# Expert rounds: next rows turned in the first round, selections one expert per round, last units turned within the block

## The chip, the cores and the metric

One core of a Trainium2 chip runs the whole program; the other cores are idle. The metric is the device time of one execution in microseconds (us). Engines are called PE (TensorE, matrix products), ACT (ScalarE), DVE (VectorE), POOL (GpSimd) and SP (SyncE, which here issues the weight loads).

## The reference

Three transformer blocks on 256 tokens of width 1024, all in fp32. The change touches one part of the second block, the mixture of experts. Its reference, cut to what matters:

```
logits = xt @ router_w                       # 256 x 8
top_val, top_idx = top_k(logits, 2)          # two experts per token
gates = softmax(top_val)
for each expert e, for the tokens that chose it:
    y = (silu(x @ w1[e]) * (x @ w3[e])) @ w2[e]    # 1024 -> 2816 -> 1024
out[token] = sum over its two experts of gate * y
```

## The kernel before

**Arithmetic.** An fp32 product is made of three: each operand is split into a rounded high part and the low rest, and `times` (L275 to L277) issues high x high, low x high and high x low. Tokens are the stationary operand where an expert's first two matrices are applied.

**The stream of weights.** All weights come as one stream of 1 MB chunks (128 x 2048 fp32). SP loads a chunk in two halves of 512 KB into a ring of three slots; the load of chunk n waits until chunk n-3 has been split. ACT makes the high part (`split_high`, L251, it waits for the landing and for PE having used the chunk three before), DVE the low part (`split_low`, L260). Both are written two chunks ahead of PE (`AHEAD`).

**An expert.** For each of 8 experts the tokens are gathered into 128 slots. `gated_pe`, `gated_act` and `gated_dve` are the expert's code on the three engines; their order is written out by hand and each engine works strictly in that order. The 2816 hidden units are handled as 11 pairs of 128 (FG = 11). Two chunks ("up", 24 matmuls of 256 columns each, `up(0)` and `up(1)`) give the units of a pair, one chunk ("down", 12 matmuls of 512 columns, 6 in `down(0)` and 6 in `down(1)`) is w2's share for it. Units of an up chunk go: ACT `activate` (silu, L720), DVE `activate` (product, L753), PE `turn` (a transpose, L677), ACT `parts` (high part, L724), DVE `parts` (low part, L758), and only then `down` can use them. A round of the loop is turn(0), up(0) with turn(1) in its middle, down(0), down(1), up(1). Ahead of it stand two ups, behind it the last pair's turn(0), turn(1), down(0), down(1).

**Beside the experts.** The callback `between` puts three kinds of work between these parts: between(0) behind the first up, between(2) behind the second, between(1) behind the last turns.
- The next expert's rows: POOL fetches them by an indirect DMA (512 KB, L3562), PE transposes them in two groups of four (`turn_rows`, L2754), ACT makes the high part (L2815) and DVE the low part (L2899). The next expert's first up waits for both groups. Group 0 stands in between(0), group 1 in between(1); for expert 0 both stand in between(1), and between(2) holds 28 small products that give the row numbers (`indices`, L2745).
- The selections: DVE makes 16 masks weighted by the gates (`weigh`, L2884), PE transposes them (`turn_weighted`, L2736), ACT sums them into gates per slot (`gates`, L2823), DVE makes 0/1 matrices (`spread`, L2892). Eight masks are made at the end of expert 6 and eight at the start of expert 7; the transposes stand in expert 7's between(0) and between(1), eight each.
- `rows` scales an expert's output by its gates (ACT L2831, DVE L2907); after expert 7 PE adds all up with 64 matmuls (L2799), 8 per expert, where expert e waits for rows(e), and rows(e) for the products of expert e-2.

Banks: `turn_rows` writes the two PSUM banks of the output of expert e+1, which hold expert e-1's output until ACT has copied it away (L2857).

Of the kernel before, what the change touches and what calls it, by code (L numbers as in the profile page):

```python
# [13 lines left out]
P = 128  # L14
# [643 lines left out]
def gated_pe(T, k, flow, x, c0, u, y, between):  # L658
# [28 lines left out]
    def turn_round(i, start=False):  # L687
        turn(0, i)
        up(0, c0 + 2, i, 1)
# [15 lines left out]
    wait_split(T, flow, c0 + 3 * FG - 1)  # L705
    down(0, c0 + 3 * FG - 1, FG - 1)
    return down(1, c0 + 3 * FG - 1, FG - 1, False, True)


def gated_act(A, k, flow, c0, u, split, between):  # L710
# [15 lines left out]
    split(A, k, flow, c0 + AHEAD)  # L726
    activate(0, c0, 0, 0)
    between(0)
    split(A, k, flow, c0 + 1 + AHEAD)
    activate(1, c0 + 1, 0, 0)  # L730
    with k.nc.Fori(0, FG - 1, engines=(ENG.Activation,)) as i:
# [7 lines left out]
    parts(0, FG - 1)  # L739
    parts(1, FG - 1)  # L740
    split(A, k, flow, c0 + 3 * FG - 1 + AHEAD)
    between(1)


def gated_dve(V, k, flow, c0, u, split, between):
# [15 lines left out]
    split(V, k, flow, c0 + AHEAD)  # L761
    activate(0, 0)
    between(0)
    split(V, k, flow, c0 + 1 + AHEAD)
    activate(1, 0)
    between(2)
    with k.nc.Fori(0, FG - 1, engines=(ENG.DVE,)) as i:
# [3 lines left out]
        activate(0, i + 1)  # L771
        split(V, k, flow, c0 + 3 + AHEAD, i)
        split(V, k, flow, c0 + 4 + AHEAD, i)
        activate(1, i + 1)
    parts(0, FG - 1)
    parts(1, FG - 1)
    split(V, k, flow, c0 + 3 * FG - 1 + AHEAD)
    between(1)
# [1938 lines left out]

def moe_pe(T, k, flow, c0, u0, read=None):
# [12 lines left out]
    def turn_weighted(n):  # L2731
        T.e.wait_ge(*T.next(flow.weighted))
        if n:
            T.e.wait_ge(*T.next(flow.spread_made))
        for g in range(8):
            ins = T.e.transpose(ps[:, g // 4, (g % 4) * P:(g % 4 + 1) * P], m.weighted[:, 8 * n + g, :],  # L2736
                                k.const("ident"))
# [32 lines left out]
    for e in range(NEXP):  # L2770
        u = e % 2
# [4 lines left out]
        def between(n):  # L2776
            if n == 0 and e:
                T.e.wait_ge(flow.kept, kept + e)
            late = e == 0 and not T.again
            if n == 2:  # L2780
                if late:
                    indices(1)
            elif e == NEXP - 1:
                turn_weighted(n)
            elif not late:
                turn_rows(e + 1, 2 - 2 * u + n, n)
            elif n == 1:
                turn_rows(e + 1, 2, 0)
                turn_rows(e + 1, 3, 1)
        x = slot_tokens(k, u)  # L2790
        gated_pe(T, k, flow, lambda kt: (x[0][:, kt, :], x[1][:, kt, :]), c0 + e * FFN_CHUNKS, u0 + e,
                 lambda half: ps[:, 2 * u + half, :], between).then_inc(flow.used, 1)
    T.e.wait_ge(*T.next(flow.spread_made))
# [15 lines left out]
def moe_act(A, k, flow, c0, u0, read=None):  # L2809
# [9 lines left out]
    def gates(n):  # L2819

        A.e.wait_ge(*A.next(flow.w_turned))
        for e in range(4):
            ins = A.e.activation(k.work[:, SCR + e * SEQ:SCR + (e + 1) * SEQ],  # L2823
                                 ps[:, e // 2, e % 2 * SEQ:(e % 2 + 1) * SEQ], ACT.Copy,
                                 accum_out=m.gate[:, 4 * n + e:4 * n + e + 1])
        if n:
            A.join()
        A.tell(ins, flow.gates_made)
# [8 lines left out]
    for e in range(NEXP):  # L2837
        u = e % 2
# [1036 lines left out]
```

## Time and profile before

| | us |
|---|---|
| median of 3 executions | 2000.21 |
| lowest, highest | 2000.16, 2003.48 |
| profiled execution | 2001.04 |
| its span, first to last instruction | 1998.7 |
| PE busy | 1884.4 (94%) |
| DVE busy | 1422.7 (71%) |
| ACT busy | 1225.5 (61%) |
| mean granted clock of TensorE | 0.979 |

The page gives one profiled execution. Busy time is a union of instructions; a timeline gives start and duration of each, and in brackets the idle time ahead of it and what ended it. An instruction's duration contains a tail in which the next has begun: matmuls of 256 columns stand 0.12 us apart at full clock though each is shown with 0.28 us. The experts run from 728 us, the first matmul of expert 0, to 1569 us.

### The profile page before, as it was taken

The page shows a single profiled execution, that of the slowest core. Times are in us where ns is not written, and L with a number is a line of the kernel's source. Part 1 is how long each engine was busy: PE and PEld are TensorE (multiplying, and loading weights), DVE is VectorE, ACT ScalarE, POOL GpSimd, SP SyncE. Part 2 cuts the span into 40 slices and gives each one's busy share as a digit, 9 for nine tenths or more (in the row PEclk, how much of TensorE's full clock was granted, in tenths as well). Part 3 has the DMA queues.
Part 4 walks back from the last instruction along what each step waited for, and adds up shares of the span by engine and source line. Part 5 has one row for each costly group of instructions (what it writes and reads, how often), then busy time and mean ns, then how long its engine had stood idle before and what let it go on. Part 6 is the DMA issues. An engine that isn't in the chain of part 4 may idle for free.

```text
span 1998.7 us, 37906 instructions
## 1 busy us (share of the span) xinstructions
PE 1884.4 (94%) x13127; PEld 1712.4 (86%) x13127; DVE 1422.7 (71%) x2202; ACT 1225.5 (61%) x2065; POOL 66.9 (3%) x106
## 2 busy tenths in 40 slices
PE   8989889899999989999999999999999898999997
PEld 7869879799989879898889888989889787779996
DVE  5555566765556759898888888989988676556555
ACT  6536455454446557777777777777777565445443
POOL 2000000000000020000000000000000022200000
PEclk9979999999999989999999999999999999999999
DMA  8526234455555459999999999999989342125552
GB/s 297 168 64 211 95 122 132 143 179 182 185 169 187 161 174 356 329 360 337 345 341 340 352 341 351 340 349 334 349 300 358 123 145 78 62 94 170 189 187 87
DMA packets 129560, 453.91 MB, mean 227 GB/s; under 512 B 15182, under 2 KB 20206, under 8 KB 129216
## 3 DMA queue, kind: packets, MB, share of 16 engines
q1 hardware_dynamic: 119920, 435.74, 62.9%
q10 hardware_dynamic: 8544, 13.30, 2.1%
q0 software_dynamic: 1008, 3.67, 0.5%
q8 instruction: 59, 0.97, 0.2%
q14 instruction: 29, 0.24, 0.0%
HBM read 450.53 MB, written 5.27 MB: 228 GB/s over the span
## 4 chain that ended last, share of the span: by engine, by line
PE 79%; DVE 9%; ACT 5%; DMA 3%; issue 3%; ACTq 0%; DVEq 0%; SPq 0%
PE ps L275 24%; PE ps L276 23%; PE ps L277 23%; DVE low L260 3%; DMA ring<-in_stream 3%; ACT high L251 2%; PE ps L1141 2%; PE ps L1124 1%; DVE xT_low L341 1%; PE ps L677 1%; PE ps L1045 1%; DVE xT_low L2899 1%; PE ps L1152 1%; PE ps L409 1%; PE ps L2799 1%
## 5 line engine op out<-in xcount | busy, mean ns | idle before, releaser
L260 DVE TENSOR_TENSOR low<-ring,high 128x1024 fp32r<-128x1024 f32 x828 | 981.2, 1222 | 250.5 <-ACT high L251 248.2
L251 ACT CAST high<-ring 128x1024 fp32r<-128x1024 f32 x828 | 835.5, 1049 | 172.0 <-PE ps L277 141.2
L275 PE MATMUL ps<-high,xT_high 128*128 128x256 f32 (+1 forms) x2552 | 767.9, 301 | 42.6 <-DVE xT_low L341 16.5
L276 PE MATMUL ps<-low,xT_high 128*128 128x256 f32 (+1 forms) x2552 | 743.4, 291 | 0.0
L277 PE MATMUL ps<-high,xT_low 128*128 128x256 f32 (+1 forms) x2552 | 741.6, 291 | 0.0
L275 PEld LDWEIGHTS ps<-high,xT_high 128*128 128x128 f32 x2552 | 483.1, 189 | 64.1 <-DVE xT_low L2899 16.7
L276 PEld LDWEIGHTS ps<-low,xT_high 128*128 128x128 f32 x2552 | 484.5, 190 | 11.2
L277 PEld LDWEIGHTS ps<-high,xT_low 128*128 128x128 f32 x2552 | 482.5, 189 | 9.6
L275 PE MATMUL ps<-high,smallT_high 128*128 128x512 f32 (+2 forms) x582 | 234.1, 402 | 7.7 <-DVE smallT_low L940 4.8
L276 PE MATMUL ps<-low,smallT_high 128*128 128x512 f32 (+2 forms) x582 | 225.8, 388 | 0.0
L277 PE MATMUL ps<-high,smallT_low 128*128 128x512 f32 (+2 forms) x582 | 225.2, 387 | 0.0
L275 PE MATMUL ps<-xT_high,high 128*128 128x256 f32 x704 | 198.4, 282 | 0.6 <-DVE xT_low L341 0.6
L276 PE MATMUL ps<-xT_low,high 128*128 128x256 f32 x704 | 198.6, 282 | 0.0
L277 PE MATMUL ps<-xT_high,low 128*128 128x256 f32 x704 | 197.6, 281 | 0.0
L275 PEld LDWEIGHTS ps<-high,smallT_high 128*128 128x128 f32 (+1 forms) x582 | 110.6, 190 | 46.6 <-DVE smallT_low L758 25.7
L275 PEld LDWEIGHTS ps<-xT_high,high 128*128 128x128 f32 x704 | 132.2, 188 | 1.9 <-issue 0.9
L276 PEld LDWEIGHTS ps<-xT_low,high 128*128 128x128 f32 x704 | 132.4, 188 | 0.9
L277 PEld LDWEIGHTS ps<-xT_high,low 128*128 128x128 f32 x704 | 133.1, 189 | 0.0
L277 PEld LDWEIGHTS ps<-high,smallT_low 128*128 128x128 f32 (+1 forms) x582 | 110.2, 189 | 24.5
L276 PEld LDWEIGHTS ps<-low,smallT_high 128*128 128x128 f32 (+1 forms) x582 | 110.3, 190 | 15.3
L720 ACT ACTIVATE work<-ps 128x128 f32<-128x128 f32 x176 | 49.0, 279 | 108.7 <-PE ps L277 108.6
L1170 ACT ACTIVATE logit<-logit,small 128x128 f32<-128x128 f32 (+1 forms) x80 | 36.2, 453 | 102.2 <-DVE small L1203 74.7
(355 smaller groups left out, 1472.4 us busy)
## 6 DMA issues: line engine op xcount, KB each, us to landing
ring<-in_stream SPq DMA_DIRECT2D x828, 512.0 KB, 5.5
bias_rows<-bias_line ACTq DMA_DIRECT2D x2, 1536.0 KB, 15.0
wide<-in_wide_rows ACTq DMA_DIRECT2D x5, 512.0 KB, 5.7
work<-bias_rows ACTq DMA_DIRECT2D x2, 1024.0 KB, 13.2
h<-in_x SPq DMA_DIRECT2D x2, 512.0 KB, 4.8
work<-bias_rows ACTq DMA_DIRECT2D x2, 512.0 KB, 7.2
token_rows<-mix ACTq DMA_DIRECT2D x1, 1024.0 KB, 4.6
consts<-in_consts ACTq DMA_DIRECT2D x1, 870.0 KB
```

What stands on the lines that cost most here:

```text
L251: A.e.copy(k.high[:, slot, cols], k.ring[:, slot, cols]).then_inc(flow.high_made, 1)
L260: V.e.tensor_tensor(k.low[:, slot, cols], k.ring[:, slot, cols], k.high[:, slot, cols].bitcast(F32), ALU.subtract).then_inc(flow.split, 1)
L275: T.e.matmul(out, x[0], w[0], start=start, stop=False, **more)
L276: T.e.matmul(out, x[0], w[1], start=False, stop=False, **more)
L277: return T.e.matmul(out, x[1], w[0], start=False, stop=stop, **more)
L341: ins = V.e.scalar_tensor_tensor(low[:, kt, 0:width], k.ps[:, at + b % 4, n * width:(n + 1) * width], g, high[:, kt, 0:width].bitcast(F32) ...
L409: ins = T.e.transpose(k.ps[:, 4 + b, (n * NT + t) * P:(n * NT + t + 1) * P], k.h[:, t, kt * P:(kt + 1) * P], k.const("ident"))
L677: ins = T.e.transpose(ps[:, 6 + f, 0:P], act[:, f, 0, :], ident)
L720: A.e.activation(silu[:, f, 0, :], hidden[:, f, 0, 0, :], ACT.Silu).then_inc(flow.silu, 1)
L1045: ins = T.e.transpose(k.ps[0:width, self.banks[n % nb], at:at + rows], src, k.const("ident", rows)[:, 0:rows])
L1141: ins = T.e.matmul(out, left, a.values(h, b), start=(b == 0), stop=(b == last))
L1170: ins = A.e.activation(L, L, ACT.Exp, bias=nmax[:, s, t:t + 1], accum_out=total[:, s, t:t + 1])
```

## The change

`between` is replaced by `beside(i)`, which is called behind the first up (i = -1) and in every round that is written out, behind up(0) (i = the round's number). Round 0 and round 9 are now written out ahead of and behind a loop over rounds 1 to 8; for experts 0 and 7 all rounds are written out, without a loop.

- Next rows: experts 1 to 6 turn group 0 at i = -1 and group 1 at i = 0. Expert 0 turns them at i = 7 and 8, and has `indices` at i = 0.
- Selections: in expert 7 one expert's two masks, two transposes, one sum and one 0/1 matrix per round (DVE masks in rounds 0 to 7, PE and ACT in 1 to 8, 0/1 matrices in 2 to 9); rows(0) in round 9. The eight masks at the end of expert 6 are gone.
- Last pair: turn(0) moves into the middle of round 9's up(1), its parts ahead of the last `activate`; turn(1) moves between down(0) and down(1).

```diff
-def gated_pe(T, k, flow, x, c0, u, y, between):
+def gated_pe(T, k, flow, x, c0, u, y, beside, unrolled):
...
             if kt == 5 and turned is not None:
-                turn(turned, i)
+                turn(*turned)
...
-    def turn_round(i, start=False):
+    def turn_round(i, start=False, last=False):
         turn(0, i)
-        up(0, c0 + 2, i, 1)
+        up(0, c0 + 2, i, (1, i))
+        if type(i) is int:
+            beside(i)
         wait_split(T, flow, c0 + 3, i)
         down(0, c0 + 3, i, start)
         down(1, c0 + 3, i, start).then_inc(flow.used, 1)
-        up(1, c0 + 4, i)
+        up(1, c0 + 4, i, (0, i + 1) if last else None)
 
     up(0, c0)
-    between(0)
+    beside(-1)
     up(1, c0 + 1)
-    between(2)
     turn_round(0, True)
-    with k.nc.Fori(1, FG - 1, engines=(ENG.PE,)) as i:
-        turn_round(i)
-    turn(0, FG - 1)
+    if unrolled:
+        for i in range(1, FG - 2):
+            turn_round(i)
+    else:
+        with k.nc.Fori(1, FG - 2, engines=(ENG.PE,)) as i:
+            turn_round(i)
+    turn_round(FG - 2, False, True)
+    c = c0 + 3 * FG - 1
+    wait_split(T, flow, c)
+    down(0, c, FG - 1)
     turn(1, FG - 1)
-    between(1)
...
-    return down(1, c0 + 3 * FG - 1, FG - 1, False, True)
+    return down(1, c, FG - 1, False, True)
```

ACT and DVE get the same shape; DVE's round and the selections on PE:

```diff
+    def one_round(i, last=False):
         parts(0, i)
         split(V, k, flow, c0 + 2 + AHEAD, i)
         parts(1, i)
         activate(0, i + 1)
+        if type(i) is int:
+            beside(i)
         split(V, k, flow, c0 + 3 + AHEAD, i)
         split(V, k, flow, c0 + 4 + AHEAD, i)
+        if last:
+            parts(0, i + 1)
         activate(1, i + 1)
...
+        def beside(i):
+            if i == -1 and e:
                 T.e.wait_ge(flow.kept, kept + e)
+            if e == NEXP - 1:
+                if 1 <= i <= NEXP:
+                    turn_weighted(i - 1)
+                return
+            if late and i == 0:
+                indices(1)
+            n = i - ROWS_LATE if late else i + 1
+            if 0 <= n < 2:
                 turn_rows(e + 1, 2 - 2 * u + n, n)
```

**Where the work stands.** DVE at the end of expert 5 and the start of expert 6; L758 is parts, L753 activate, L260 the splits, L2899 the next rows. Before:

```order
650 L758 TENSOR_TENSOR smallT_low<-ps,smallT_high 128x128 x2
651 L260 TENSOR_TENSOR low<-ring,high 128x1024 x2
652 L2899 SCALAR_TENSOR_TENSOR xT_low<-ps,cols,xT_high 128x128 x4
653 L260 TENSOR_TENSOR low<-ring,high 128x1024 x2
654 L753 TENSOR_TENSOR work<-ps,work 128x128
655 L2899 SCALAR_TENSOR_TENSOR xT_low<-ps,cols,xT_high 128x128 x4
656 L260 TENSOR_TENSOR low<-ring,high 128x1024 x2
657 L753 TENSOR_TENSOR work<-ps,work 128x128
```

After, where the same lines are L774, L769, L260 and L2918:

```order
748 L260 TENSOR_TENSOR low<-ring,high 128x1024 x4
749 L774 TENSOR_TENSOR smallT_low<-ps,smallT_high 128x128
750 L769 TENSOR_TENSOR work<-ps,work 128x128
751 L774 TENSOR_TENSOR smallT_low<-ps,smallT_high 128x128
752 L260 TENSOR_TENSOR low<-ring,high 128x1024 x4
753 L769 TENSOR_TENSOR work<-ps,work 128x128
754 L2918 SCALAR_TENSOR_TENSOR xT_low<-ps,cols,xT_high 128x128 x4
755 L260 TENSOR_TENSOR low<-ring,high 128x1024 x2
756 L769 TENSOR_TENSOR work<-ps,work 128x128
757 L774 TENSOR_TENSOR smallT_low<-ps,smallT_high 128x128
```

One L2899 group has left the place between the two experts' splits; the other has stayed behind the next expert's first activate, and a parts step stands ahead of the last activate.

PE at the end of expert 5, before (L677 turn, L2754 next rows):

```order
4312 L700 REGISTER_ALU
4313 L700 COMPARE_AND_BRANCH
4314 L677 MATMUL ps<-consts,work 128x128 x2
4315 L2754 MATMUL ps<-consts,mix 128x128 x4
4316 L275 MATMUL ps<-high,smallT_high 128x512
4317 L276 MATMUL ps<-low,smallT_high 128x512
4318 L277 MATMUL ps<-high,smallT_low 128x512
```

and after:

```order
5123 L275 MATMUL ps<-high,smallT_high 128x512
5124 L276 MATMUL ps<-low,smallT_high 128x512
5125 L277 MATMUL ps<-high,smallT_low 128x512
5126 L677 MATMUL ps<-consts,work 128x128
5127 L275 MATMUL ps<-high,smallT_high 128x512
```

The second turn stands between the halves of the last down chunk, and the next rows are no longer there.

DVE in expert 7, before (L2884 masks, L2892 0/1 matrices, L2907 rows), and after (L2906, L2913):

```order
684 L2884 TENSOR_SCALAR work<-consts,work 128x128 x8
685 L260 TENSOR_TENSOR low<-ring,high 128x1024 x2
686 L753 TENSOR_TENSOR work<-ps,work 128x128
687 L2892 TENSOR_SCALAR spread<-ps 128x512 x2
688 L2884 TENSOR_SCALAR work<-consts,work 128x128 x8
689 L2907 SCALAR_TENSOR_TENSOR xT_low<-proj,small,xT_high 128x8x128
690 L260 TENSOR_TENSOR low<-ring,high 128x1024 x2
```

```order
814 L260 TENSOR_TENSOR low<-ring,high 128x1024 x2
815 L774 TENSOR_TENSOR smallT_low<-ps,smallT_high 128x128
816 L769 TENSOR_TENSOR work<-ps,work 128x128
817 L2906 TENSOR_SCALAR work<-consts,work 128x128 x2
818 L2913 TENSOR_SCALAR spread<-ps 128x256
819 L260 TENSOR_TENSOR low<-ring,high 128x1024 x4
```

What stood in one piece ahead of expert 7's first rounds stands in small pieces, one per round.

## Rows read from the trace of the kernel before

**Rows 1.** The page's head: span, and busy time by engine

```profile
span 1998.7 us, 37906 instructions
...
PE 1884.4 (94%) x13127; PEld 1712.4 (86%) x13127; DVE 1422.7 (71%) x2202; ACT 1225.5 (61%) x2065; POOL 66.9 (3%) x106
```

**Rows 2.** The page's chain that ended last, shares by line

```profile
PE ps L275 24%; PE ps L276 23%; PE ps L277 23%; DVE low L260 3%; DMA ring<-in_stream 3%; ACT high L251 2%; PE ps L1141 2%; PE ps L1124 1%; DVE xT_low L341 1%; PE ps L677 1%; PE ps L1045 1%; DVE xT_low L2899 1%; PE ps L1152 1%; PE ps L409 1%; PE ps L2799 1%
```

**Rows 3.** Timeline of PE: last up of expert 5, turns, expert 6's first up

```profile
1334.83 0.28 PE L275 MATMUL ps<-high,xT_high 128*128 128x256 f32 x1
...
1337.68 0.27 PE L677 MATMUL ps<-consts,work 128*128 128x128 f32 x1
1338.73 0.33 PE L677 MATMUL ps<-consts,work 128*128 128x128 f32 x1 [0.78 <-DVE work L753]
...
1343.79 0.39 PE L275 MATMUL ps<-high,xT_high 128*128 128x256 f32 x1 [1.49 <-DVE xT_low L2899]
```

**Rows 4.** Timeline of DVE, same place

```profile
1336.12 2.36 DVE L260 TENSOR_TENSOR low<-ring,high 128x1024 fp32r<-128x1024 f32 x2 [0.29 <-ACT high L251]
...
1339.39 0.29 DVE L758 TENSOR_TENSOR smallT_low<-ps,smallT_high 128x128 fp32r<-128x128 f32 x1 [0.52 <-ACT smallT_high L724]
```

**Rows 5.** Timeline of ACT, same place

```profile
1335.03 2.00 ACT L251 CAST high<-ring 128x1024 fp32r<-128x1024 f32 x2 [0.65 <-PE ps L277]
...
1339.10 0.27 ACT L724 CAST smallT_high<-ps 128x128 fp32r<-128x128 f32 x1 [0.70 <-PE ps L677]
```

**Rows 6.** Timeline of PE in expert 7: selections, turns of rounds 0 to 2

```profile
1447.66 1.03 PE L2736 MATMUL ps<-consts,work 128*128 128x128 f32 x8
...
1451.39 0.27 PE L677 MATMUL ps<-consts,work 128*128 128x128 f32 x1
...
1457.40 0.48 PE L677 MATMUL ps<-consts,work 128*128 128x128 f32 x1 [3.97 <-DVE work L753]
...
1465.76 0.27 PE L677 MATMUL ps<-consts,work 128*128 128x128 f32 x1
...
1474.59 0.27 PE L677 MATMUL ps<-consts,work 128*128 128x128 f32 x1
```

**Rows 7.** Windows: busy time by engine, granted clock, DMA share, GB/s

```profile
1451.00:1466.00 15.00, 11.03 (x70) 10.19 (x69) 13.48 (x23) 9.01 (x13) 0.00 (x0) 0.89 0.62 207
1466.00:1475.00 9.00, 9.00 (x66) 8.28 (x65) 8.13 (x11) 6.92 (x11) 0.00 (x0) 1.00 0.95 317
```

**Rows 8.** Groups by line, 780 to 1600 us: masks and 0/1 matrices

```profile
L2884 DVE TENSOR_SCALAR work<-consts,work 128x128 f32<-128x128 f32 x16 | 4.3, 340 | 0.0
...
L2892 DVE TENSOR_SCALAR spread<-ps 128x512 fp32r<-128x512 f32 x4 | 2.6, 686 | 1.2 <-ACT work L2823 1.2
```

**Rows 9.** Timeline of PE: expert 7's last up, and the final sums

```profile
1542.24 0.28 PE L275 MATMUL ps<-high,xT_high 128*128 128x256 f32 x1
...
1551.51 0.50 PE L2799 MATMUL ps<-xT_high,spread 128*128 128x512 f32 x1 [1.37 <-DVE spread L2892]
...
1556.23 0.50 PE L2799 MATMUL ps<-xT_high,spread 128*128 128x512 f32 x1 [0.65 <-DVE xT_low L2907]
```

**Rows 10.** Timeline of PE: expert 0's last up, and expert 1's first

```profile
823.61 0.28 PE L275 MATMUL ps<-high,xT_high 128*128 128x256 f32 x1
...
833.61 0.38 PE L275 MATMUL ps<-high,xT_high 128*128 128x256 f32 x1 [2.09 <-DVE xT_low L2899]
```

**Rows 11.** Windows: behind the row numbers of expert 0, and start of expert 1

```profile
737.00:740.00 3.00, 3.00 (x16) 3.00 (x16) 2.04 (x4) 2.15 (x3) 1.68 (x2) 0.51 0.50 183
...
840.00:849.00 9.00, 8.84 (x62) 7.89 (x62) 8.39 (x11) 6.83 (x11) 0.00 (x0) 1.00 0.75 249
```

**Rows 12.** Timeline of PE in expert 2: the longest wait within rounds

```profile
956.74 0.50 PE L275 MATMUL ps<-high,smallT_high 128*128 128x512 f32 x1 [1.89 <-DVE smallT_low L758]
```

**Rows 13.** The chain that ended last, ahead of that wait

```profile
945.75 8.40 DMA ring<-in_stream
```

**Rows 14.** DMA queues in 744:834 (expert 0's loop), the code queue: packets, MB, share

```profile
q8 instruction: 1, 0.02, 0.1%
```

**Rows 15.** The same in 1590:1640, code without a loop

```profile
q8 instruction: 3, 0.05, 0.4%
```

More of the change, by code:

```diff
@@ L735, in gated_act, with gated_dve @@
         activate(0, c0 + 2, i, i + 1)
+        if type(i) is int:
+            beside(i)
         split(A, k, flow, c0 + 3 + AHEAD, i)
         split(A, k, flow, c0 + 4 + AHEAD, i)
+        if last:
+            parts(0, i + 1)
         activate(1, c0 + 4, i, i + 1)
-    parts(0, FG - 1)
+    split(A, k, flow, c0 + AHEAD)
+    activate(0, c0, 0, 0)
+    beside(-1)
+    split(A, k, flow, c0 + 1 + AHEAD)
+    activate(1, c0 + 1, 0, 0)
+    one_round(0)
+    if unrolled:
+        for i in range(1, FG - 2):
+            one_round(i)
+    else:
+        with k.nc.Fori(1, FG - 2, engines=(ENG.Activation,)) as i:
+            one_round(i)
+    one_round(FG - 2, True)
     parts(1, FG - 1)
     split(A, k, flow, c0 + 3 * FG - 1 + AHEAD)
-    between(1)
-def gated_dve(V, k, flow, c0, u, split, between):
+def gated_dve(V, k, flow, c0, u, split, beside, unrolled):
     ps, n = k.ps, P
@@ L759, in parts, with one_round @@
             flow.act_low, 1)
[L761 to L767, printed above, removed]
+    def one_round(i, last=False):
         parts(0, i)
@@ L771, in gated_dve @@
         activate(0, i + 1)
+        if type(i) is int:
+            beside(i)
         split(V, k, flow, c0 + 3 + AHEAD, i)
         split(V, k, flow, c0 + 4 + AHEAD, i)
+        if last:
+            parts(0, i + 1)
         activate(1, i + 1)
-    parts(0, FG - 1)
+    split(V, k, flow, c0 + AHEAD)
+    activate(0, 0)
+    beside(-1)
+    split(V, k, flow, c0 + 1 + AHEAD)
+    activate(1, 0)
+    one_round(0)
+    if unrolled:
+        for i in range(1, FG - 2):
+            one_round(i)
+    else:
+        with k.nc.Fori(1, FG - 2, engines=(ENG.DVE,)) as i:
+            one_round(i)
+    one_round(FG - 2, True)
     parts(1, FG - 1)
     split(V, k, flow, c0 + 3 * FG - 1 + AHEAD)
-    between(1)
 def hidden_of(k):
@@ L2770, in moe_pe @@
     for e in range(NEXP):
-        u = e % 2
+        u, late = e % 2, e == 0 and not T.again
         T.e.wait_ge(*T.next(flow.part_low, 2))
@@ L2837, in moe_act, with beside @@
     for e in range(NEXP):
-        u = e % 2
-        def between(n):
-            if e == 0 and not A.again:
-                if n == 1:
-                    A.next(flow.product)
-                    high(1, 2, 0)
-                    high(1, 3, 1)
+        u, late = e % 2, e == 0 and not A.again
+        def beside(i):
+            if e == NEXP - 1:
+                if 1 <= i <= NEXP:
+                    gates(i - 1)
+                if i == NEXP + 1:
+                    A.e.wait_ge(*A.told(flow.gates_made))
+                    rows(0, m.rows(0))
                 return
-            if e < NEXP - 1:
+            if late and i == 0:
+                A.next(flow.product)
+            n = i - ROWS_LATE if late else i + 1
+            if 0 <= n < 2:
                 high(1 - u, 2 - 2 * u + n, n)
-                return
-            gates(n)
-            if n == 0:
-                A.e.wait_ge(*A.told(flow.gates_made))
-                rows(0, m.rows(0))
-        gated_act(A, k, flow, c0 + e * FFN_CHUNKS, u0 + e, split_high, between)
+        gated_act(A, k, flow, c0 + e * FFN_CHUNKS, u0 + e, split_high, beside, late or e == NEXP - 1)
         if e < NEXP - 1:
```

88 lines of the change are left out of this document (28 added, 60 removed).

## The prediction

> **What bounds the kernel now.** I read the page's head first: PE is busy 94% of the 1998.7 us span [rows 1], so time can be won only where PE waits or works slowly. The chain by line comes next: the three matmul lines carry 70% of it, the load of the ring and the splits a few per cent each [rows 2]. The third view is PE's timeline in the stretch that the change touches, where each idle time in brackets is a candidate. In the experts' part there are three kinds.
>
> First, each expert's end. At the end of expert 5 the last up starts at 1334.83, the second turn waits 0.78 us for DVE's product, and the next expert's first up waits 1.49 us for DVE's low part of the next rows [rows 3]. From last up to next up it is 1343.79 - 1334.83 = 8.96 us. Six ends are alike (those of experts 1 to 6); the end of expert 0 takes 833.61 - 823.61 = 10.00 us, as both groups of next rows are turned there [rows 10].
>
> Second, expert 7's first round. Its second turn waits 3.97 us for DVE, and from there the chip grants half the clock for a while (0.89 in the mean over 15 us). The first round lasts 1465.76 - 1451.39 = 14.37 us, the following one 8.83 [rows 6, 7].
>
> Third, the end of expert 7: 1551.51 - 1542.24 = 9.27 us from its last up to the final sums, with a wait of 1.37 us for the 0/1 matrices, and then a wait of 0.65 us at expert 2's sums [rows 9]; the same wait stands at experts 4 and 6.
>
> **The new end of an expert, step by step.** I place each engine's steps on a clock that starts at the last up (1334.83), with the durations of before.
>
> Up takes 2.85 us to the next turn at 1337.68 [rows 3]; the turn moved into it adds 0.05. PE reaches down(0) at 2.9. But down(0) needs the parts of turn(0), and these stand on DVE behind both halves of a split that starts at 1336.12 and takes 2.36, that is until 3.65 [rows 4]. ACT is done with its casts at 2.2 [rows 5] and is no hindrance. With 0.28 for the low part, down(0) starts at 3.95. So a wait of 1.0 us is new. Down(0) is half a chunk. The whole chunk of 12 and the four next-row transposes fill 1338.89 to 1342.30, where the last wait begins (1343.79 less 1.49); without 0.45 for the transposes (four of eight that take 1.03 [rows 6], less what the tail hides) and 0.15 of tail it is 2.85, half of it 1.4. So turn(1) stands at 5.4; its product was made at about 4.1 and costs no wait now. From a turn to usable parts it is 1338.73 to 1339.68: ACT starts 0.37 later and DVE 0.29 after that and takes 0.29 [rows 3, 4, 5]. Down(1) starts at 6.4 where it could have at 5.45, a second new wait of 0.95. It ends at 7.85, and the next expert's first up follows at once, since its rows have been ready for 80 us.
>
> So 7.85 replaces 8.96: 1.1 less. The four transposes now stand in round 0 and cost their 0.45 there. That leaves 0.65, and six ends give **3.9 us**. Expert 0: 10.00 - 7.85 - 0.9 for its eight transposes, now in rounds 7 and 8, gives **1.25 us**.
>
> What hides the rest? Four high and four low parts more stand in round 0 on ACT and DVE (about 1.1 us each). DVE is busy 8.13 of 9.0 us in a plain stretch [rows 7]. The splits run two chunks, 5.7 us, ahead of PE, and that lead takes a delay of 1.1 us; it is worked off by the 0.9 us of free time per round. Were the cover gone, PE would wait up to 1.1 us in round 0 of six experts: 6.6 us. POOL's indirect DMAs move with the second group (they wait for it), from the old end to about 10 us behind an expert's start; a full expert lies between fetch and use, so only the ring can suffer (below). At the start of expert 0 `indices` moves behind one up. Before, the clock stood at half behind it [rows 11]; three us at half clock cost 1.5. It may fall again or not, and I take no change, with -1.5 to +1.5 as ends.
>
> **Expert 7.** The first round falls from 14.37 to a plain 8.83: 5.5 saved. The eight transposes at 1447.66 go (0.9) and eight pairs enter the rounds at 2/8 of 1.03, about 0.23 each, 1.8 in all. DVE gets two masks (4.3/16 x 2 = 0.54) and one 0/1 matrix (half of 686 ns, 0.34) per round [rows 8]: 0.9 us into 0.9 us of free time, while PE's round grows to 9.05. It just fits, so I take no wait, and bound it by 0.3 us in each of six rounds, 1.8 us. Sum up to the last up: 5.5 + 0.9 - 1.8 = 4.6.
>
> Its end: 7.85 as above, plus 0.8, because rows(0) (ACT, then a DVE step over 1024 columns, as long as a half split) stands in round 9 and holds DVE's splits back; 8.65 replaces 9.27, 0.6 saved. Against this, rows(1) is no longer made during the wait for the 0/1 matrices: the sums of expert 1 now wait for it, then those of 3, 5 and 7, four waits for three. ACT can start rows(1) only behind the last split, so the first of them is about 1.0 and I take 0.8 us more in all. Expert 7 gives 4.6 + 0.6 - 0.8 = **4.4 us**.
>
> **Code and the ring.** Experts 0 and 7 run without a loop. In expert 0's loop PE's code queue fetched one packet of 16 KB in 90 us, in code without a loop three in 50 us [rows 14, 15]. So each unrolled expert fetches some five more and the six others one more each, about 16. They share the DMA engines with the ring, and the ring has little to spare: behind an expert's start the DMA share falls to 0.75 in 840:849 since splits are late and slots stay full [rows 11], and then it has to catch up. Expert 2's longest wait, 1.89 us, is such a case: a half chunk took 8.40 us to land [rows 12, 13]. Bounds for the 16 fetches: 0, as they are 0.26 MB beside the 277 MB of eight experts (33 chunks of 1 MB each); and 16 x 1.89 = 30 us if each brought such a wait. Most of an expert passes without one, so I stay near the lower end and take 0.1 each, **-1.5 us**. A gain from the loop's absence is bounded too: two ups and a down need 2 x 2.85 + 2.85 = 8.55 of a round's 8.83, so at most 0.28 in 16 rounds, 4.5 us; I take 0, as the moved parts still stand behind splits.
>
> The Trainium skill says in "Runtime: NRT & Kernel Launch", section "Instruction fetch mechanics", that code is fetched ahead in sequence and mostly hidden, while a taken branch to a page outside the window makes the engine wait, a reason to unroll. The small number of packets in the loop agrees that a loop's body is kept; no row shows a wait at the branch. By that rule the code term would be 0 and the sum 1.5 us larger.
>
> **Sum.** 3.9 + 1.25 + 4.4 - 1.5 = 8.05 us. The profiled execution took 2001.04, its span 1998.7; so 1993.0 for such an execution, and with the median of 2000.21, 0.83 lower, **1992.2 us**, 0.4% faster.
>
> **Rivals.**
> - *Fewer waits, ring as the bound (chance 0.18).* PE asks for weights at a higher mean rate, the row fetch of 512 KB comes just when the ring catches up, and what the ends save is waited for in rounds 1 to 3 at smallT_low or at a split. For it: rows 11 to 13. Against it: in the new order DVE's splits around an expert's start are spaced more evenly, as only one group of rows stands between them. The ends' 5.15 us would be lost and expert 7 kept: about 1997.3, within 0.2%.
> - *The new waits are as long as the old (0.07).* If DVE's split in the last up starts later than at 1336.12, because of a late landing, both waits grow; at 1.1 us more per end the six ends give nothing. 1996 or so with expert 7 kept.
> - *Slower through code (0.08).* The 16 fetches in straight code hold up the ring's packets or PE itself. Decisive is 0.6 us per fetch: 9.55 us are then gone. At 0.9 each the time is 2000.21 - 9.55 + 14.4 = 2005. For it: the ring runs close to full share in rounds; against it: 0.26 MB is little.
> - *The change does more than I count (0.12).* The start's half clock goes (1.5), loops cost what unrolling gives back (up to 4.5), and ring waits as in expert 2 go as splits are spaced evenly (2 to 3): 1985.
>
> My forecast has the remaining 0.55. A measurement of this kernel can tell about 0.2%, 4 us, from no change; 1996.2 is that border. The forecast's own case reaches from 1988 to 1996 by the bounds above (expert 7's 1.8, the start's 1.5, covers in round 0). For 8 in 10 I reach to the ring's case and near the fourth: 1986.5 to 1998.5. Faster: 0.55 + 0.12 + a third of the first two rivals, 0.75. Slower: 0.07. Within 0.2%: 0.18.
>
> **What would show it.** In the profile after: at the end of an expert two waits near 1.0 and 0.95 us for the low parts of smallT, none for xT_low, and 7.85 us from last up to next up; expert 7's first round under 9.3 us and no half clock near 1457; its rounds 2 to 7 at about 9.05; four waits in the final sums; twelve or so more packets in PE's code queue. The forecast is wrong if rounds 1 to 3 of the experts show new waits for ring or smallT_low, if unrolled rounds without selections (expert 0, 1 to 6) are longer than 8.85, or if expert 7's rounds exceed 9.3.

## The result and the profile after

| us | before | after |
|---|---|---|
| median of 20 executions each | 2003.27 | 1998.57 |
| lowest, highest | 1999.18, 2010.43 | 1995.49, 2007.40 |
| ratio, 95% interval | | 0.9978, 0.9968 to 0.9988 |
| profiled execution, its span | 2001.04, 1998.7 | 2000.64, 1998.3 |
| experts' part in that profile | 841.71 | 839.31 |

The change makes the kernel faster by 0.22% (0.12 to 0.32%), about 4.4 us, where 8 us were forecast. The larger set of executions puts the level of before at 2003.3 instead of 2000.2, so only the ratio is used below. The "experts' part" is read from PE's timeline, from the first matmul of expert 0 (728.00 before, 730.32 after) to the first instruction behind the final sums. It leaves out the rest of the program, whose own variation hides a few us. Each profile is one execution: that of before lies 2.2 us below its median, that of after 2.1 us above, so the two traces show less of a gain than the medians.

The page's head and the chain of after, against [rows 1, 2]:

```profile
span 1998.3 us, 37140 instructions
...
PE 1886.2 (94%) x13127; PEld 1715.8 (86%) x13127; DVE 1418.8 (71%) x2206; ACT 1224.8 (61%) x2065; POOL 67.9 (3%) x106
...
q8 instruction: 70, 1.15, 0.2%
...
PE ps L275 21%; PE ps L276 20%; PE ps L277 20%; DMA ring<-in_stream 8%; DVE low L260 7%; ACT high L251 3%; PE ps L1167 2%; PE ps L1150 1%; DVE xT_low L341 1%; PE ps L1071 1%; PE ps L677 1%; ACT xT_high L329 1%; PE ps L409 1%; DVE xT_low L2918 1%; PE ps L1178 1%
```

The busy times are nearly those of before. What moved is the chain: the ring's load went from 3% to 8%, the low splits from 3% to 7%, the matmuls from 70% to 61%. More of the chain passes through the weights.

PE's timeline at the end of expert 5 in after, the place of [rows 3]:

```profile
1338.21 0.27 PE L677 MATMUL ps<-consts,work 128*128 128x128 f32 x1
...
1340.59 0.47 PE L275 MATMUL ps<-high,smallT_high 128*128 128x512 f32 x1 [1.03 <-DVE smallT_low L774]
...
1342.06 0.27 PE L677 MATMUL ps<-consts,work 128*128 128x128 f32 x1
...
1343.01 0.51 PE L275 MATMUL ps<-high,smallT_high 128*128 128x512 f32 x1 [0.68 <-DVE smallT_low L774]
```

Here stand the two forecast waits, and none for xT_low. The last up starts at 1336.43, the next expert's first at 1344.52: 8.09 us. The same stretch takes 7.98 in the kernel with lighter loads below, so about 0.1 us of this end comes with the full loads and 0.13 was missing from the forecast 7.85.

ACT's timeline at the same place, against [rows 5]:

```profile
1342.37 0.27 ACT L729 CAST smallT_high<-ps 128x128 fp32r<-128x128 f32 x1 [2.50 <-PE ps L677]
1342.53 2.00 ACT L251 CAST high<-ring 128x1024 fp32r<-128x1024 f32 x2
```

ACT stands idle for 2.50 us in front of the parts of turn(1), with the next split behind it in order.

Expert 7's first rounds in after, PE's timeline and the window, against [rows 6, 7]:

```profile
1454.10 0.27 PE L677 MATMUL ps<-consts,work 128*128 128x128 f32 x1
...
1462.85 0.27 PE L677 MATMUL ps<-consts,work 128*128 128x128 f32 x1
...
1465.92 0.38 PE L2766 MATMUL ps<-consts,work 128*128 128x128 f32 x2
...
1471.81 0.27 PE L677 MATMUL ps<-consts,work 128*128 128x128 f32 x1
```

```profile
1448.00:1463.00 15.00, 15.00 (x115) 14.26 (x114) 13.87 (x18) 12.39 (x17) 0.00 (x0) 1.00 0.84 287
```

The first round takes 8.75 instead of 14.37 us, PE is busy throughout, and the granted clock is 1.00 where it was 0.89. A round with a pair of selections takes 8.96. The final sums have their four waits, against three [rows 9]:

```profile
1553.43 0.50 PE L2826 MATMUL ps<-xT_high,spread 128*128 128x512 f32 x1 [0.68 <-DVE xT_low L2926]
...
1558.14 0.50 PE L2826 MATMUL ps<-xT_high,spread 128*128 128x512 f32 x1 [0.66 <-DVE xT_low L2926]
...
1562.84 0.50 PE L2826 MATMUL ps<-xT_high,spread 128*128 128x512 f32 x1 [0.64 <-DVE xT_low L2926]
...
1567.52 0.50 PE L2826 MATMUL ps<-xT_high,spread 128*128 128x512 f32 x1 [0.60 <-DVE xT_low L2926]
```

So the planned savings are there, yet the experts' part is only 2.4 us shorter. Most of the rest is given back within rounds. PE's idle time within rounds (each bracket in its timeline from the start of an expert's round 1 to its last pair's turns) adds up to 3.2 us in before and 8.2 in after. (The expectations below say 3.3 and 7.2; the 7.2 leaves out two waits of 0.59 and 0.49 us in the last rounds of experts 0 and 4.) Expert 6, which had none, has 2.3: from its timeline and its chain

```profile
1371.88 0.33 PE L677 MATMUL ps<-consts,work 128*128 128x128 f32 x1 [0.91 <-DVE work L769]
...
1375.43 0.50 PE L275 MATMUL ps<-high,smallT_high 128*128 128x512 f32 x1 [0.75 <-DVE smallT_low L774]
```

```profile
1364.40 8.44 DMA ring<-in_stream
```

with again a half chunk that takes 8.4 us to land, as in [rows 13]. The waits of ACT for the ring, 736 to 1545 us, of before and of after:

```profile
ACT high L251 <- DMA ring<-in_stream: 22.1, 48, 1.9
```

```profile
ACT high L251 <- DMA ring<-in_stream: 48.8, 113, 1.9
```

They have more than doubled in these two executions. By experts, from first up to next first up, the change shows as this: experts 0 to 6 together take 716.70 us in before and 718.11 in after, so their gain is gone; expert 7, up to the final sums, takes 106.81 and 102.29.

### The profile page after: what moved, and what is told of

Same layout as the page of the kernel before. It is cut to its first block, busy times and chain, and to the rows that moved or that the text cites. A ratio compares the mean times of both kernels' runs of the same rounds, so it can differ in the third digit from the quotient of the medians.

```text
span 1998.3 us, 37140 instructions
## 1 busy us (share of the span) xinstructions
PE 1886.2 (94%) x13127; PEld 1715.8 (86%) x13127; DVE 1418.8 (71%) x2206; ACT 1224.8 (61%) x2065; POOL 67.9 (3%) x106
## 4 chain that ended last, share of the span: by engine, by line
PE 70%; DVE 12%; DMA 8%; ACT 6%; issue 2%; DVEq 0%; SPq 0%; ACTq 0%
PE ps L275 21%; PE ps L276 20%; PE ps L277 20%; DMA ring<-in_stream 8%; DVE low L260 7%; ACT high L251 3%; PE ps L1167 2%; PE ps L1150 1%; DVE xT_low L341 1%; PE ps L1071 1%; PE ps L677 1%; ACT xT_high L329 1%; PE ps L409 1%; DVE xT_low L2918 1%; PE ps L1178 1%
## 5 line engine op out<-in xcount | busy, mean ns | idle before, releaser
L260 DVE TENSOR_TENSOR low<-ring,high 128x1024 fp32r<-128x1024 f32 x828 | 982.6, 1222 | 252.5 <-ACT high L251 247.6
L251 ACT CAST high<-ring 128x1024 fp32r<-128x1024 f32 x828 | 838.7, 1051 | 189.6 <-PE ps L277 134.8
L276 PEld LDWEIGHTS ps<-low,smallT_high 128*128 128x128 f32 (+1 forms) x582 | 110.9, 190 | 16.1
```

The costliest lines, as they stand in the source:

```text
L251: A.e.copy(k.high[:, slot, cols], k.ring[:, slot, cols]).then_inc(flow.high_made, 1)
L260: V.e.tensor_tensor(k.low[:, slot, cols], k.ring[:, slot, cols], k.high[:, slot, cols].bitcast(F32), ALU.subtract).then_inc(flow.split, 1)
L276: T.e.matmul(out, x[0], w[1], start=False, stop=False, **more)
```

## The experiments

The theory is that the ring, not an engine, took the gain back. The rivals are the moved row fetch, the code without loops, splits held back behind the last turns, and new waits of PE's own.

**Lighter loads, before and after.** Both kernels with three quarters of each half chunk in the experts (and from the fourth chunk of expert 0 on); the rest of a slot keeps older weights, and the products are made with these. The number of instructions on the engines is unchanged, and a quarter of the weights is left out.

```diff
-            cols = slice(half * HALF, (half + 1) * HALF)
+            cols = slice(half * HALF, (half + 1) * HALF - (HALF // 4 if light else 0))
...
-    stream_part(k, k.main, 0, part, 0)
+    stream_part(k, k.main, 0, k.moe_at + RING, 0)
+    stream_part(k, k.main, k.moe_at + RING, k.moe_at + MOE_CHUNKS, 0, True)
+    stream_part(k, k.main, k.moe_at + MOE_CHUNKS, part, 0)
```

> The kernel before, but each half chunk of the experts' weights is loaded only to three quarters, so that the ring is never short; the rest of the slot keeps older weights, so the experts compute with partly wrong weights, in the same number of instructions. Theory (the ring took back what the change saved at the ends): the 3.3 us of waits within rounds that the trace of before shows in experts 2 to 4 go, nothing else: 3 to 5 us below before, waits of ACT for the ring near 0. Rival (the change is worth little whatever the ring does): same here.

> The changed kernel with the same lighter loads. Theory (ring): the 7.2 us of waits within rounds go, and the experts' part, first matmul of expert 0 to the end of the final sums, becomes 8 to 10 us shorter than that of before_light, as my sum without its code term said (9.55). Rival (the ends' saving is eaten by DVE's and ACT's longer round 0, by code fetches or by PE's own new waits): the difference stays at 2 to 5 us, as with full loads.

before_light: 0.9964 (0.9949 to 0.9978) of before, experts' part 837.40 us. after_light: 0.9900 (0.9874 to 0.9926), experts' part 825.25. The medians, 1998.64 and 1985.93, stand 12.7 us apart, the experts' parts 12.15. PE's idle time within rounds is 0.0 us in both, and ACT's waits for the ring are 0.8 and 1.7 us. By experts, 0 to 6 take 712.21 and 705.51 us and expert 7 takes 107.05 and 100.83: without the ring's waits the gain of experts 0 to 6 is there, 6.7 us. Three windows over 850 to 1140 us, of before, of after and of after_light:

```profile
850.00:1140.00 290.00, 280.37 (x1951) 254.61 (x1950) 254.65 (x336) 223.01 (x337) 2.80 (x3) 1.00 0.96 347
```

```profile
850.00:1140.00 290.00, 281.12 (x1959) 256.13 (x1958) 252.83 (x333) 221.29 (x334) 2.21 (x2) 1.00 0.96 348
```

```profile
850.00:1140.00 290.00, 284.82 (x1995) 260.54 (x1994) 255.88 (x336) 221.78 (x340) 2.21 (x2) 1.00 0.77 266
```

With full loads the DMA share is 0.96 in both before and after (347 and 348 GB/s). So the ring costs the kernel before 7 us by the ratio (4.3 in the experts' parts of the two profiles), and the changed one about 15 (0.9978 less 0.9900 is 0.78%, 15.6 us; 14.1 by the profiles). With their intervals these are 7 give or take 3 and 15.6 give or take 6. The change without the ring's limit is worth 12 us, more than the 9.55 of my sum. A rival within this test is that fewer bytes make the engines themselves faster; in this window DVE's low splits average 1221 ns in after and in after_light, and ACT's high parts 1052 and 1051 ns, so it falls. The executions of before on this chip spread over 16 us (1999.2 to 2015.3), those of before_light over 5 (1996.7 to 2001.5). That spread is not all waiting: the mean granted clock of those of before runs from 0.980 down to 0.972, the long ones having the lower clock (0.972 in the one of 2015.28), against 0.979 to 0.975 for before_light.

**How near the limit is the rate?** after_94 loads 15/16 of each half chunk, and is otherwise after_light.

> The changed kernel with 15/16 of each half chunk loaded within the experts (weights partly stale). If the ring's rate is barely short (PE asks for 105 MB per 300 us against what 16 queues bring), 6% fewer bytes take most of the waits within rounds away: from 7.2 us to under 2.5, and most of the 14 us between after (839.31) and after_light (825.25) for the experts' part. Rival (the waits come from late issue behind late splits, not from the rate): a quarter of the effect of after_light or less, 836 us or more.

0.9933 (0.9908 to 0.9958), experts' part 829.04 us, idle within rounds 2.2. Six per cent fewer bytes recover 10.3 of the 14.1 us by the profiles, but that execution is the shortest of four, 4.9 us below their median; by the ratios it is 9.0 of 15.6. So more than half of the loss goes with a small part of the bytes. That PE asks for a rate just above what arrives fits this, but is not shown by itself. The window 850 to 1140 us and ACT's waits for the ring in after_94:

```profile
850.00:1140.00 290.00, 284.33 (x1991) 259.83 (x1989) 255.44 (x338) 223.46 (x341) 2.21 (x2) 1.00 0.92 328
```

```profile
ACT high L251 <- DMA ring<-in_stream: 12.2, 29, 1.1
```

**The row fetch in the middle of an expert.**

```diff
             G.e.wait_ge(flow.product, turn * (3 * NEXP + 3) + 3 + 2 * (e - 2))
+            if turn == 0 and e > 3:
+                G.e.wait_ge(flow.used, k.moe_at + (e - 3) * FFN_CHUNKS + 18)
```

> The changed kernel, but the fetches of rows for experts 4 to 7 wait until PE has used 18 chunks of the expert that runs, so that they do not fall into the first rounds. Theory that the moved fetch is what starves the ring: the waits within rounds of experts 1 to 4 (0.44, 1.47, 1.12, 1.46 us in the trace of after) fall to under 0.3 each and 3 to 4 us are won against after. Rival (the ring is short on its own, by late splits and its rate): they stay within 1 us of after in sum; expert 6, which has no fetch, keeps waits like its 2.3 us.

0.9983 (0.9967 to 1.0000), experts' part 842.05 us, idle within rounds 10.0. Nothing is won: the fetch's place among the first rounds is not the cause. The waits of experts 1 to 4 add up to 7.7 us against 4.8 in after, so the rival's "within 1 us" missed too, in the direction of a loss. Where it falls it costs something (rounds of 10.5 and 10.4 us in the middle of experts 1 and 2).

**Experts 0 and 7 without a loop, in the kernel before.**

```diff
+    if unrolled:
+        for i in range(1, FG - 1):
+            turn_round(i)
+    else:
+        with k.nc.Fori(1, FG - 1, engines=(ENG.PE,)) as i:
+            turn_round(i)
```

> The kernel before; only experts 0 and 7 are written out without a loop on the three engines, in the same order of work. Theory (code fetch is nearly free; my term was 0.1 us per packet): some 10 more packets in PE's code queue, rounds of experts 0 and 7 at 8.8 us as in the loop, within 1.5 us of before. Rival (straight code slows the ring or PE): at 0.6 us per packet 6 us slower, with waits in the rounds of experts 0 and 7, which had none.

1.0006 (0.9992 to 1.0020); 67 packets in the code queue against 59. By the whole time, no change, though the interval reaches 4 us, so that the 1.5 us of my term are not excluded. In the trace rounds without a loop take 8.73 us where the ring is in time, looped ones 8.81 to 8.84, but expert 7 has rounds of 9.1 and 9.7 too. The profiled execution is a long one (2007.40): its experts' part is 845.93, 4.2 us over before, and ACT waits for the ring 103 times:

```profile
ACT high L251 <- DMA ring<-in_stream: 41.9, 103, 1.6
```

That is nearly as much as in after, in the order of work of before. So the doubling of these waits from before to after, read above from one execution each, could be a difference between executions or come with the straight code; it doesn't show by itself what the change does. The weight of the argument lies on the timed light kernels.

**The last pair as before.** Only the change's last block is undone: both turns behind the last up, parts behind the last activate, then the whole down chunk.

```diff
-        up(1, c0 + 4, i, (0, i + 1) if last else None)
+        up(1, c0 + 4, i)
...
+    turn(0, FG - 1)
+    turn(1, FG - 1)
     wait_split(T, flow, c)
     down(0, c, FG - 1)
-    turn(1, FG - 1)
```

> The changed kernel, but the last pair is turned as before: turn(0) and turn(1) both behind the last up, parts behind the last activate, then the whole down chunk. From the timeline of before: turn(1) waits 0.8, the parts are ready when down(1) comes, so the end takes 2.85 + 1.2 + 2.9 = 6.95 us from last up to next up against 7.75 to 7.85 in after, with one wait of 0.8 us instead of two of 1.0 and 0.7. If the ends decide: 5 to 6 us faster than after. If the ring decides: the ends are shorter by 0.8 each, waits within rounds grow by nearly as much, and the time stays within 2 us of after.

> The kernel undo_last (last pair turned as before) with the experts' loads at three quarters, as in after_light. It gives what the place of the last turns costs PE itself, without the ring. From the ends, 6.95 against 7.75 us, seven times: the experts' part is 5 to 7 us shorter than the 825.25 of after_light, near 819.5. If it is so, the rest of the 13.7 us between after and undo_last at full loads (839.31 and 825.61) is the ring's. Rival (turn order matters only through the ring): within 1 us of 825.25.

undo_last: 0.9925 (0.9900 to 0.9950), median 1991.15 us, the experts' part 825.61. It is faster than both kernels: 15 us below before, and its interval lies wholly below that of after. Against after it is 10.6 us by the ratios, twice the 5 to 6 us expected. The end in its timeline (last up at 1325.88, next expert at 1333.01, 7.13 us) has one wait:

```profile
1328.71 0.27 PE L677 MATMUL ps<-consts,work 128*128 128x128 f32 x1
1329.84 0.33 PE L677 MATMUL ps<-consts,work 128*128 128x128 f32 x1 [0.86 <-DVE work L769]
```

undo_last_light: 0.9876 (0.9852 to 0.9901), experts' part 817.26 us against 825.25. So the place of the last turns costs PE 8.0 us by itself: 0.85 in each of the ends of experts 1 to 6 (7.98 against 7.13), 1.27 and 0.85 at those of experts 0 and 7, and 0.7 in the final sums. The remaining 5.7 of the 13.7 us between after and undo_last in the profiles come with the ring (idle within rounds 5.1 against 8.2), as far as one profile of each can tell.

**The same block alone, on the kernel before.** Turn(0) goes into the last up and turn(1) behind down(0), the next rows follow it; ACT and DVE as in the change.

```diff
-    turn(0, FG - 1)
-    turn(1, FG - 1)
-    between(1)
+    turn_round(FG - 2, False, True)
     wait_split(T, flow, c0 + 3 * FG - 1)
     down(0, c0 + 3 * FG - 1, FG - 1)
+    turn(1, FG - 1)
+    between(1)
```

> The kernel before with the last block's change alone: turn(0) in the last up, parts ahead of the last activate, turn(1) behind down(0), and the next rows (or the selections) behind that turn as they stood behind it before. Theory: a loss by itself. Down(0) waits 1.0 us, and the next rows' parts come 1.3 us later on ACT and DVE, so that from last up to next up it takes about 10.3 us instead of 8.96: 8 to 10 us slower than before, more if the ring suffers. Rival (the move is a gain or neutral, and what was lost lies elsewhere): within 2 us of before or faster.

1.0133 (1.0112 to 1.0153), 27 us slower; experts' part 870.77. The direction was right, the size three times too small. The end of expert 5 (from 1353.91 to 1364.63) takes 10.7 us, 0.4 more than worked out:

```profile
1358.15 0.48 PE L275 MATMUL ps<-high,smallT_high 128*128 128x512 f32 x1 [1.13 <-DVE smallT_low L766]
...
1364.63 0.39 PE L275 MATMUL ps<-high,xT_high 128*128 128x256 f32 x1 [2.39 <-DVE xT_low L2915]
```

The eight ends are 15.8 us longer than those of before, among them a 3.4 us wait at the end of expert 0. The experts' part is 29.1 us longer, and what I had left out is the clock. At the start of expert 2, behind a wait of 2.39 us at 943.54, the granted clock is 0.50; in before it is 1.00 at that place:

```profile
944.00:947.00 3.00, 3.00 (x17) 3.00 (x16) 2.29 (x2) 0.84 (x1) 0.00 (x0) 0.50 0.89 307
```

```profile
934.80:938.80 4.00, 4.00 (x34) 4.00 (x35) 2.65 (x3) 2.14 (x5) 0.00 (x0) 1.00 1.01 393
```

Added up over windows of 2.5 us, before loses 3.4 us of its experts' part to two such stretches (near 738 and 1457), last_only 17.1 to ten. The eight new ones stand at 838, 943, 968, 1053, 1253, 1461, 1469 and 1581, each behind a wait of 1.8 to 3.4 us. They are worth 13.7 us, an estimate from the clock in these windows. It does not fall behind every such wait: at 1156.46 and 1364.63 PE had waited 2.38 and 2.39 us, and the clock stayed at 1.00. Ends and clock together make 29.5 us. Rounds of 8.9 to 9.0 us in experts 1, 3, 5 and 7, where before had 8.8, are longer at full clock; they and smaller differences nearly cancel, and why those rounds are longer stays open.

**Is it the split held behind turn(1)?** ACT splits first, DVE puts half of the split ahead of the parts.

```diff
+    split(A, k, flow, c0 + 3 * FG - 1 + AHEAD)
     parts(1, FG - 1)
-    split(A, k, flow, c0 + 3 * FG - 1 + AHEAD)
...
+    split(V, k, flow, c0 + 3 * FG - 1 + AHEAD, 0, (0,))
     parts(1, FG - 1)
-    split(V, k, flow, c0 + 3 * FG - 1 + AHEAD)
+    split(V, k, flow, c0 + 3 * FG - 1 + AHEAD, 0, (1,))
```

> The changed kernel; only the last step of an expert is reordered: ACT splits the next chunk ahead of the parts of turn(1), DVE one half of it ahead and one behind. PE's own order and its two waits per end stay as in after. In the trace of after ACT stands idle 2.50 us at each end with that split behind it. Theory (the last block starves the ring, because the splits that free its slots stand behind turn(1)): ends as long as in after or 0.2 us longer, waits within rounds fall from 7.2 to under 4.5 us, the kernel is 3 to 6 us faster than after. Rival (only PE's two waits matter, ring waits come from chance and rate): within 1.5 us of after.

0.9973 (0.9955 to 0.9991), experts' part 838.30 us, idle within rounds 6.3. The split does stand earlier (ACT's cast at 1239.35 runs during the wait), but the kernel is as fast as after within 1 us, and the 3 to 6 us did not come. The held split is not what took the gain. A small effect isn't excluded: the waits within rounds are 1.8 us shorter than in after, the ends of experts 2 to 4 about 0.6 us longer, and behind a wait of 1.87 us in expert 7's end this execution ran at half clock from about 1546 to 1553 (0.50 in 1548 to 1552), some 3.4 us that the profile of after doesn't have.

**Removing the first of the two waits.** In after, turn(0) three eighths of an up earlier, and its parts between the halves of the split.

```diff
-            if kt == 5 and turned is not None:
+            if kt == (2 if turned is not None and turned[0] == 0 else 5) and turned is not None:
...
-        split(V, k, flow, c0 + 4 + AHEAD, i)
+        split(V, k, flow, c0 + 4 + AHEAD, i, (0,) if last else (0, 1))
         if last:
             parts(0, i + 1)
+            split(V, k, flow, c0 + 4 + AHEAD, i, (1,))
```

> The changed kernel, last block kept (turn(1) behind down(0)), but its first wait removed: turn(0) stands three eighths earlier in the last up, and ACT and DVE make its parts between the two halves of the split instead of behind both. Theory of the ends: the wait of 1.0 us ahead of down(0) goes (0 to 0.2 left), that of down(1) grows to at most 1.0; the end takes 6.7 to 7.0 us as in undo_last, and the kernel is 5 to 10 us faster than after. Rival: the end is shorter, but waits within rounds grow as much, within 2 us of after.

0.9934 (0.9908 to 0.9960), median 1989.56 us, experts' part 828.11: as fast as undo_last, from the other side. One wait is left at an end:

```profile
1331.52 0.27 PE L677 MATMUL ps<-consts,work 128*128 128x128 f32 x1
1332.47 0.50 PE L275 MATMUL ps<-high,smallT_high 128*128 128x512 f32 x1 [0.68 <-DVE smallT_low L775]
```

The ends of experts 1 to 5 take 6.8 to 7.0 us. Idle within rounds is 7.1 us and the kernel is still 8.8 us faster than after by the ratios, 11 by the profiles: a shorter end is not simply eaten by the ring.

**The other two parts alone.** rows_only moves the second group of next rows of experts 1 to 6 into round 0, on the kernel before; sel_only is the change with next rows and last pair as before: the edit of undo_last, and the second group of next rows (for expert 0 both groups) behind the last turns again. Cut from rows_only's edit, PE's part:

```diff
         up(0, c0 + 2, i, 1)
+        if start:
+            between(3)
...
-                turn_rows(e + 1, 2 - 2 * u + n, n)
+                if n != 1:
+                    turn_rows(e + 1, 2 - 2 * u + n // 3, n // 3)
```

> The kernel before with one part of the change: the second group of next rows of experts 1 to 6 in round 0 (written out ahead of the loop on ACT and DVE); expert 0, the selections and the last pair as before. Static theory: the ends of experts 1 to 6 fall from 8.96 to 6.95 us, 0.45 comes back in round 0, 1.5 us per expert, 9 us in all; the ring, with three quarters of the waits it had in after, takes 2 to 4 of it back: 5 to 8 us faster than before. Rival (the ring takes all that the ends give): within 2 us of before.

> The change's selections alone: experts 0 and 7 written out, one expert's masks per round in expert 7, row numbers of expert 0 in round 0; next rows and last pair as before. Theory: expert 7 gives 4 to 6 us (its 3.97 us wait and the stretch at half clock go), and as it starts no earlier, the ring has no part in it: 4 to 6 us faster than before, waits in expert 7's rounds under 1 us. Rival (the ring or DVE eats this too): within 2 us of before.

rows_only: 0.9981 (0.9968 to 0.9993), experts' part 836.61, most ends 7.07 us long, with one wait of 0.8 us. sel_only: 0.9980 (0.9965 to 0.9995), experts' part 836.42; expert 7 takes 101.9 instead of 106.8 us. Each gives 4 us in the whole time and 5 in the experts' part. Rows_only is below its expected 5 to 8, but not by the ring as far as its profile shows: experts 1 to 6 are 7.9 us shorter than in before, with 3.7 us idle within rounds against 3.2. What takes it back is expert 7, 2.2 us longer (109.02 against 106.81), and 0.6 us in expert 0: expert 7's rounds, and expert 5's, take 9.00 us at full clock where before had 8.8.

## Why the prediction missed

By its own steps:

- **What bounds the kernel.** "PE is busy 94%", so waits of PE are what can be won: half right. The loads stood at 0.96 of their share and 347 GB/s in the very stretch at stake, and I read that only for one place. Lighter loads alone make the kernel before 7 us faster, with as many instructions on every engine.
- **The end of an expert.** Both new waits are there: 1.0 forecast for the first and 1.03 idle in the trace; 0.95 from turn(1) to down(1) forecast, and 0.95 from the start of the one to the start of the other in the trace (0.68 idle and the turn's 0.27). The length is nearly right too (7.85 forecast, 7.98 in after_light, 8.09 in after). With the ring relieved, experts 1 to 6 gave 5.25 us instead of 3.9, expert 0 gave 1.45 instead of 1.25.
- **Expert 7.** The first round fell to 8.75 (8.83 forecast), the half clock is gone, rounds with selections take 8.96 (9.05). With the ring relieved its period fell by 6.2 us (107.05 to 100.83) where 5.2 were forecast, and the sums grew by the 0.8 forecast.
- **The missed term.** "I stay near the lower end and take 0.1 each, -1.5 us", the term for code and ring, is the step that failed. Code has no visible price (before_unrolled: 1.0006, up to 1.0020), but the ring took about 8 us: 12.15 of experts' part at light loads against 4.4 timed (and against 2.4 in the profiles, which would make it 9.75). I had tied the ring's risk to the code packets and priced it per packet. The right question was what rate PE would ask for once its waits were shorter: the stream was near its limit already, and six per cent fewer bytes bring more than half of the loss back. Whether straight code beside a full ring is a part of these 8 us is not separated; the interval of before_unrolled bounds it at 4 us.
- **The size.** The term was 6.2 us too small and the others together 2.6 too small (12.15 against 9.55), so part of the miss is hidden by luck: with the others as forecast, 1.8 us would have been left. Of the 6.4 us between 1992.2 and the median of 1998.57, 3.1 are not the change's at all but the level of before, 2000.21 by three executions and 2003.27 by twenty.
- **The rival "ring as the bound"** named the mechanism and a gain of 2.9 us, nearer to the 4.4 measured than my 8.05, and was given 0.18. Its picture came too: in the profiles experts 0 to 6 gain nothing (1.4 us longer), where at light loads they gain 6.7, and expert 7 keeps 4.5 of its 6.2. Its price, 5.15 us, was too low, as it left expert 7's gain whole.
- **The last block.** I worked out its two waits, 1.95 us, but set them only against the old end, which had the next rows in it. Against the same end without the rows (7.13 us in undo_last) it is a loss of 0.85 per end (7.98 less 7.13), 8.0 us in all at light loads. The forecast of the whole was not wrong by that, but the change contained a part that takes 8.0 of the 20.1 us that the others bring at light loads (837.40 less 817.26), and it could be seen: the product that turn(1) needs is ready 1.1 us after the last up, while the way through ACT and DVE to the parts takes 0.95 and had been hidden behind six matmuls of down(0).
- **What would show it.** The signs for the single steps came, the code queue's with 11 more packets (59 and 70) for the twelve or so. Signs against the forecast came as well: new waits for smallT_low within the rounds, as in expert 6 above, and one round of expert 7 of 9.39 us, over the 9.3.

## What to carry to other kernels

When an engine is 94% busy and the loads beside it run at 96% of their share, either can be the bound; before pricing shorter waits, divide the bytes by the new time, and try the kernel with a few per cent fewer bytes, which tells the load's part in one run. A chain through two other engines needs work to stand in front of it: put the turn first and all independent matmuls behind it, and compare each moved step with the arrangement that has every other step of the change, not with the old kernel. Test the parts of a change apart: here two parts gave about 15 us together, and the third took 10 of them back. Look at the granted clock before calling a stretch slow without a reason: half clock behind longer waits was nearly half of what the last block cost alone. And compare waits of single traces only after one more execution, or one kernel with the same order of work, has shown how far they vary.

## What the runs showed that I had not expected

A loop's rounds have their own constant length: 8.81 to 8.84 us in most experts, 8.88 to 8.93 in expert 4 of before and before_light, and in experts 1 and 6 of after and of the kernels with its code, at light loads too; 9.00 in experts 5 and 7 of rows_only; without a loop it is 8.73. The source lines and the waits are the same; what differs may be where the code of the expert lies, which no run here isolates. The Trainium skill's "Runtime: NRT & Kernel Launch", section "Instruction fetch mechanics", says that a taken branch may have to wait for its page. The trace doesn't bear that out for these rounds: from 1380 to 1440 us in after, over six of expert 6's rounds, no packet moved in a code queue.

The parts do not add up: last_only loses 27 us on the kernel before, and the same block costs 10 in the full change; rows_only and sel_only shorten the experts' part by 5.1 and 5.3 us, and both together, in undo_last, by 16.1. For last_only the order of what stands behind it (the next rows' parts) makes the ends longer, and half clock behind the longer waits does much of the rest. For the other two the clock has a share as well: by windows of 2.5 us it takes 3.4 us of the experts' part in before and rows_only, 5.1 in sel_only and 1.7 in undo_last, so 3.4 of the 5.7 us that are missing between the sum of the parts and the whole are half clock. Such a stretch depends on waits of one execution, so a single profile can have one more or one less. Why shorter ends win nearly in full in undo_last and parts_early, though PE then asks for a still higher mean rate (351 GB/s in undo_last, and 353 in rows_only in the same window), stays open: the ring's share of the loss has been measured at light loads, not its rule.
